# Small inputs laid out for their use, sample attention in transposed form, and the sample's up columns queued with PSUM banks of their own

## The diff under test

The host lays out x (`xpT`, `xsT`), the cached k and v, the states and the parameters as the kernel uses them, and gets the state outputs in the layout in which they lie on the chip. x for layer 0 is loaded with a cast straight into `xT`. The gMLP weights of both layers are masked once. Prompt attention scores are exponentiated 1024 wide in place of 512. The sample's attention is tile 8 of the common loop, after tile 3; its product with v gives features on the partitions, with the sum of weights from a matrix of ones. A sample column of the up projection runs after the prompt's, out of a queue; its state is premultiplied on GpSimd and added there. Semaphore waits that TensorE has already passed are dropped.

```diff
     def take(self, s, n, freed):
-        if s[-1] == "S" and self.bank_hole is not None:
-            b = self.bank_hole
-            self.bank_hole = None
+        if s[0] in ("gate", "br", "up") and s[1] == 0 and s[-1] in ("S", "AB") and not (s[0] == "up" and s[3] % 11 > 7):
+            free = [6, 7] if s[-1] == "S" else [0, 2, 4]
         else:
-            b = self.bank_next
...
+            free = range(0, 8, 2) if n == 2 else range(8)
+        b = min(free, key=lambda i: max(self.bank_at[i:i + n]))

     def steps_mixer(self, g, l):
...
+        if l > 0:
+            o += [("tr", g, l, 0, t) for t in T[:4]]
...
+        else:
+            o += [("fm", g, l, "q", c, "A") for c in range(4)] + [("fm", g, l, "k", 0, "A")]
...
-        if g == 0:
-            at += [[("sa0", g, l)], [("sa1", g, l)], [("spv", g, l)], [("atr", g, l, 8)]]
+        at, A = [], self.att_tiles(g)          # [0, 1, 2, 3, 8, 4, 5, 6, 7] for g == 0
+        for n in range(len(A) + 2):
+            if n < len(A):
+                at.append([("as", g, l, A[n])])
+            if 0 <= n - 1 < len(A):
+                at.append([("pv", g, l, A[n - 1])])
+            if 0 <= n - 2 < len(A) and A[n - 2] < 8:
+                at.append([("atr", g, l, A[n - 2])])

     def steps_up(self, g, l, hf):
-            for p in P:
-                o += col(j, "a", p)
-            o, states = o + states, []
+            o += col(j, "a", "AB") + sample(j - 1, 2)
             for jj, p in late:
                 o += self.glu(g, l, jj, p)
-            for p in P:
-                o += col(j, "g", p)
-            late = [(j, p) for p in P]
+            o += col(j, "g", "AB") + sample(j - 1, 2)
+            late = [(j, "AB")]

     def steps_down(self, g, l, hf, late):
+        if hf == 1 and l == L - 1 and g + 1 < NG:
+            o += [("xt", g + 1, "A"), ("xt", g + 1, "B")]
...
-                elif g + 1 < NG:
-                    o += [("tr", g + 1, 0, 0, t - 1)] if 1 <= t < 8 else []

     def pe(self, e):          # prompt scores: both heads' groups in one pair of banks
+                for ci in ...:
+                    u = s + (ci,)
+                    b, before = self.take(u, 2, ("act_exp", u))
...
+            elif k == "pv":   # sample
+                for gI in range(2):
+                    lo, hi = gI * 64, gI * 64 + 64
+                    e.matmul(ps[lo:hi, b, :], lhsT=self.vaug[:, 8, gI, 0:64], rhs=P[:, 2 + gI, :], start=True, stop=False)
+                for gI in range(2):
+                    e.matmul(ps[lo:hi, b + 1, :], lhsT=self.ones[:], rhs=P[:, 2 + gI, :], start=True, stop=False)
...
+                for q in range(16):
+                    for gI in range(2):
+                        r = e.matmul(ps[lo:hi, b, :].rearrange("p (h q t) -> p h q t", h=4, q=16)[:, :, q, :],
+                                     lhsT=self.vc[q // 8][:, q % 8, lo:hi], rhs=P[:, gI, q * 32:(q + 1) * 32],
+                                     start=False, stop=(q == 15))
-            elif k == "fsts":
-                for i in range(2 * nj):
-                    r = e.transpose(ps[0:32, b, i * 128:(i + 1) * 128], self.fcl_s[:, pc % 2, i, :], self.identf[:])
-            elif k == "sffn":
-                for c in range(2 * UP_PIECES[pc][3]):
-                    r = e.transpose(ps[:, b, c * 32:(c + 1) * 32], self.ld[0:32, h + c * 128:h + (c + 1) * 128], self.identf[0:32, 0:32])

     def act(self, e):
-                    for gI in range(2):
-                        e.activation(self.tb[:, (t % 2) * 4 + gI * 2 + ci, :], ps[:, self.bank[u], :], AF.Exp,
-                                     scale=0.125).then_inc(*sg("act_exp").up(u))
+                    e.activation(self.tb[:, n:n + 2, :].rearrange("p a b -> p (a b)"), self.pss(self.bank[u], 1024), AF.Exp,
                                   scale=0.125).then_inc(*sg("act_exp").up(u))

     def dve(self, e):         # a sample column of the up projection
                     e.scalar_tensor_tensor(c[:, :, 1:8], P[:, :, 0:7], w1, c[:, :, 1:8], ALU.mult, ALU.add).then_inc(*sg("dve_tap1").up(s))
-                    e.scalar_tensor_tensor(c[:, :, 0:1], cy[:, :, 1:2], w1, c[:, :, 0:1], ALU.mult, ALU.add).then_inc(*sg("dve_tap2").up(s))
                     e.wait_ge(*sg("dve_tap1").at(s))
                     e.scalar_tensor_tensor(c[:, :, 2:8], P[:, :, 0:6], w0, c[:, :, 2:8], ALU.mult, ALU.add).then_inc(*sg("dve_tap0").up(s))
-                    e.scalar_tensor_tensor(c[:, :, 0:2], cy[:, :, 0:2], w0, c[:, :, 0:2], ALU.mult, ALU.add).then_inc(*sg("dve_tapc").up(s))

     def pool(self, e):
+            if k == "xt":
+                if g > 0:
+                    e.wait_ge(*sg("pe_up").at(("up", g - 1, L - 1, 21, "g", p)))
+                e.dma_start(out=self.xT[:, :, t0:t0 + n], in_=self.xsT if p == "S" else self.xpT[g, t0 // 512]
+                            ).then_inc(*dm("xt" + p).up(s))
+            elif k == "se":
+                e.tensor_tensor(se, st, self.p_sw(l, 0, j0, nj, 32), ALU.mult)
+                e.tensor_tensor(se1, st[:, :, :, 1:32:2], self.p_sw(l, 1, j0, nj, 16), ALU.mult).then_inc(*sg("pool_st").up(s))
+                e.tensor_tensor(se[:, :, :, 0:32:2], se[:, :, :, 0:32:2], se1, ALU.add).then_inc(*sg("pool_se").up(s))
+            elif k == "cy" and s[-1] == "S":
+                e.tensor_tensor(c, c, self.se[:, pc % 2, i, :].rearrange("p (s r) -> p s r", r=2), ALU.add
+                                ).then_inc(*sg("pool_cy").up(s))
```

More of the change, by code:

```diff
@@ L22 @@
 SLOT_EL = 4096
+UP_ORDER = tuple(h + j for _, _, j0, nj in UP_PIECES for h in (0, 22) for j in range(j0, j0 + nj))
+NPRM = 212
 NSLOT = 3
@@ L208, in y16, with new @@
         return self.wide(4 if t == 8 else t % 4)
+    def new(self, e, waits):
+        seen, out = self.seen.setdefault(e, {}), []
+        for sem, n in waits:
+            if seen.get(sem.name, 0) < n:
+                seen[sem.name] = n
+                out.append((sem, n))
+        return out
     def wide(self, i):
@@ L248, in take @@
     def take(self, s, n, freed):
-        if s[-1] == "S" and self.bank_hole is not None:
-            b = self.bank_hole
-            self.bank_hole = None
-        else:
-            b = self.bank_next
[L254 to L259, removed]
-        before = []
[L261 to L264, removed]
+        if s[0] in ("gate", "br", "up") and s[1] == 0 and s[-1] in ("S", "AB") and not (s[0] == "up" and s[3] % 11 > 7):
+            free = [6, 7] if s[-1] == "S" else [0, 2, 4]
+        else:
+            free = range(0, 8, 2) if n == 2 else range(8)
+        b = min(free, key=lambda i: max(self.bank_at[i:i + n]))
+        before = []
+        for i in range(b, b + n):
+            if self.bank_user[i] is not None and self.bank_user[i] not in before:
+                before.append(self.bank_user[i])
+            self.bank_user[i] = freed
+            self.bank_at[i] = self.bank_no
+        self.bank_no += 1
         self.bank[s] = b
@@ L371, in glu, with s_cols, sample @@
         return [("silu", g, l, j, p), ("prod", g, l, j, p)]
+    def s_cols(self, g, l, hf):
+        out = []
+        for j in range(hf * 11, hf * 11 + 11):
+            out += [[("up", g, l, j, "a", "S"), ("cy", g, l, j, "a", "S")],
+                    [("up", g, l, j, "g", "S"), ("cy", g, l, j, "g", "S")]]
+        return out if g == 0 else []
     def steps_up(self, g, l, hf):
-        o, T, P = [], self.tiles(g), self.pts(g)
-        T2, P2 = self.rest(g)
+        o, T = [], self.tiles(g)
+        T2 = self.rest(g)[0]
         J = list(range(hf * 11, hf * 11 + 11))
+        S = self.s_cols(g, l, hf)
         def col(j, w, p):
             return [("up", g, l, j, w, p), ("cy", g, l, j, w, p)]
+        done = []
+        def sample(j, n):
+            out, G = [], done[:]
+            while S and n and S[0][0][3] <= j:
+                c = S.pop(0)
+                out += c
+                n -= 1
+                if c[0][4] == "g":
+                    done.append(c[0][3])
+            for jj in G:
+                done.remove(jj)
+                out += self.glu(g, l, jj, "S")
+                if jj % 11 in (1, 3, 5, 7, 9, 10):
+                    out += [("fsts", g, l, 6 * hf + (jj % 11) // 2)]
+            return out
         if g == 0:
-            o += [("sffn", g, l, 6 * hf), ("sffl", g, l, 6 * hf + 2)]
+            o += [("se", g, l, 6 * hf), ("sffl", g, l, 6 * hf + 2)]
         if hf == 0:
@@ L389, in steps_up @@
             o += self.glu(g, l, J[0], "A")
[L390 to L395, removed]
+            for j in J[:2]:
+                for w in ("a", "g"):
+                    o += col(j, w, "B")
+            o += self.glu(g, l, J[0], "B")
+            late = [(J[1], "A"), (J[1], "B")]
         else:
             for w in ("a", "g"):
-                for p in P:
-                    o += col(J[0], w, p)
-            for p in P:
[L401 to L406, removed]
+                o += col(J[0], w, "AB")
+            o += col(J[1], "a", "AB") + sample(J[0], 1)
```

(111 more changed lines are left out.)

723 lines of the change are left out of this document (244 added, 479 removed).

## The program it belongs to

```python
h = x @ w_in[l]                    # q | k | v | gu | gv | sb | sc | sh
attn = swa_attend(q, k, v, window=128, ALiBi bias, per-head sinks)   # sample: 128 cached k/v rows + 8 new
gv = layer_norm(gv); sv = tril(ws) @ gv + bs; gm = gu * sv           # chunks of 128 (sample: 8)
scv = sb * causal_dwconv(sc * sh, mixconv_w, past)
gates = sigmoid(x @ w_gate + b_gate)
mix = (gates0*(attn @ p_attn) + gates1*(gm @ p_gmlp) + gates2*(scv @ p_conv)) @ w_o
x = layer_norm(ALPHA * x + mix)
up = causal_dwconv(x @ w_up, conv_w, past) + b;  a, g = split(up)
x = layer_norm(ALPHA * x + (silu(g) * a) @ w_down)
# outputs: x, new k/v windows, last two rows of both convolutions, normalised gv of the sample
```

## Baseline

| | |
|---|---|
| time, median of 3 | 4421.53 us |
| the three times | 4420.4, 4421.53, 4444.31 us |
| span of the profiled execution, slowest core (core 1) | 4450.1 us |
| spans of the 8 cores | 4401.6 to 4450.1 us |
| PE busy | 4210.1 us (95%), 22842 matmuls |
| DVE busy | 2720.7 us (61%) |
| ACT busy | 1854.0 us (42%) |
| POOL busy | 968.9 us (22%) |
| chain that ended last | PE 79%, DVE 10%, issue 6%, ACT 3%, DMA 1% |

### Profiler output for the unedited kernel

The page is one execution under the profiler, slowest core; times in us unless marked ns, Lnnn a source line. Parts: engine busy times, 40 slices in busy tenths (PEclk is TensorE's granted clock), DMA queues, the critical chain, the costliest instruction groups (busy, mean ns, idle before and its releaser), DMA issues.

```text
span 4450.1 us, 73369 instructions; the slowest of 8 cores (4401.6 to 4450.1 us)
## 1 busy us (share of the span) xinstructions
PE 4210.1 (95%) x22842; PEld 2019.1 (45%) x22842; DVE 2720.7 (61%) x3609; ACT 1854.0 (42%) x3377; POOL 968.9 (22%) x1246
## 2 busy tenths in 40 slices
PE   6899999899999999989999999999999999999998
PEld 3444444444444444444444444444444444444444
DVE  2636775646776655764756646665656747666657
ACT  3224554324454234542534326442545326342444
POOL 1001431101430005310342004210142005310053
PEclk9888998799999999999999999999999999999999
DMA  8557565357455322113234122212234122212221
GB/s 151 124 113 145 123 126 114 66 136 153 117 135 161 94 102 90 55 48 104 100 103 143 62 97 91 74 48 75 105 107 128 65 95 92 80 41 82 96 88 63
DMA packets 114530, 443.93 MB, mean 100 GB/s; under 512 B 21386, under 2 KB 31154, under 8 KB 91058
## 3 DMA queue, kind: packets, MB, share of 16 engines
q0 software_dynamic: 65552, 295.98, 26.2%
q1 hardware_dynamic: 33346, 71.94, 5.5%
q10 hardware_dynamic: 15264, 71.31, 4.3%
HBM read 429.55 MB, written 95.62 MB: 118 GB/s over the span
## 4 chain that ended last, share of the span: by engine, by line
PE 79%; DVE 10%; issue 6%; ACT 3%; DMA 1%; DVEq 0%; ACTq 0%; SPq 0%; POOL 0%; POOLq 0%
PE ps L654 51%; PE ps L824 14%; PE ps L678 8%; PE ps L807 2%; DVE x_tok L1212 1%; DVE tw L1509 1%; DVE tb L1278 1%; PE ps L700 1%; DVE x_tok L1489 1%; PE ps L627 1%; DVE tw L1325 1%; DVE gvst L1311 1%; ACT tb L988 1%; PE ps L690 1%; PE ps L735 1%
## 5 line engine op out<-in xcount | busy, mean ns | idle before, releaser
L654 PE MATMUL ps<-xT,wr 128*128 128x512 bf16 (+1 forms) x12816 | 2683.7, 367 | 98.8 <-ACT xT L953 37.7
L654 PEld LDWEIGHTS ps<-xT,wr 128*128 128x128 bf16 x12816 | 1209.1, 99 | 1477.2 <-issue 258.1
L1088 ACT ACTIVATE tw<-ps,prm 128x1024 f32<-128x1024 f32 (+1 forms) x448 | 459.6, 1027 | 635.9 <-PE ps L654 633.1
L1509 DVE SCALAR_TENSOR_TENSOR tw<-ps,prm,tw 128x1023 f32<-128x1023 f32 (+1 forms) x448 | 471.5, 1052 | 290.5 <-ACT fcl L1104 134.7
L824 PE MATMUL ps<-ar 128*128 128x512 bf16 x2904 | 637.9, 380 | 4.2 <-DVE tw L1511 4.1
L1058 ACT ACTIVATE tb<-ps,prm 128x1024 bf16<-128x1024 f32 (+1 forms) x200 | 216.5, 1083 | 724.9 <-PE ps L654 722.8
L1511 DVE SCALAR_TENSOR_TENSOR tw<-ps,prm,tw 128x1022 f32<-128x1022 f32 (+1 forms) x448 | 471.9, 1053 | 49.0 <-DVE tw L1509 2.8
L1620 POOL TENSOR_TENSOR ar<-tw 128x1024 bf16<-128x1024 f32 (+1 forms) x224 | 423.7, 1894 | 352.8 <-ACT tw L1119 199.1
L1577 POOL DMA_DIRECT2D wr<-wscr x198 | 110.2, 557 | 1528.2 <-PE ps L678 712.5
L824 PEld LDWEIGHTS ps<-ar 128*128 128x128 bf16 x2904 | 282.6, 98 | 338.1 <-issue 7.6
L1450 DVE TENSOR_TENSOR tw<-ps,tb 128x1024 f32<-128x1024 f32 (+1 forms) x136 | 158.0, 1162 | 392.6 <-PE ps L678 392.4
(11 more groups left out here) (165 smaller groups left out, 3234.9 us busy)
## 6 DMA issues: line engine op xcount, KB each, us to landing
wr<-wscr POOLq DMA_DIRECT2D x108, 1024.0 KB, 5.3
wr<-wscr POOLq DMA_DIRECT2D x72, 768.0 KB, 4.8
wr<-wpk POOLq DMA_DIRECT2D x36, 1024.0 KB, 11.7
wscr<-wr ACTq DMA_DIRECT2D x36, 1024.0 KB, 9.4
wr<-wpk POOLq DMA_DIRECT2D x24, 768.0 KB, 9.2
wscr<-wr ACTq DMA_DIRECT2D x24, 768.0 KB, 7.5
ar<-wdscr POOLq DMA_DIRECT2D x12, 1536.0 KB, 9.2
x_tok<-xp SPq DMA_DIRECT2D x32, 512.0 KB, 5.3
```

What stands on the lines that cost most here:

```text
L654: r = e.matmul(ps[:, b + h // 512, 0:m], lhsT=W[:, kc, c0:c0 + 128], rhs=self.xT[:, kc, t0 + h:t0 + h + m], start=(kc == 0), stop=(kc == 7))
L1088: e.activation(c, P, AF.Identity, bias=self.p_fcb(l, col), scale=self.p_fcw(l, 2, col)).then_inc(*sg("act_up").up(s))
L1509: e.scalar_tensor_tensor(c[:, 1:n], P[:, 0:n - 1], w1, c[:, 1:n], ALU.mult, ALU.add).then_inc(*sg("dve_tap1").up(s))
```

## On the chip

The kernel now needs 3.1% less time.

The changed kernel takes 4300.88 us, the median of its five runs, where the kernel before takes 4421.53 us: 120.65 us less, a quotient of 0.973. The ratio estimated from the undisturbed runs is 0.9687, with a 95% interval of 0.962 to 0.9755. The changed kernel's times lie between 4297.03 and 4316.36 us then, so differences of a few us are read from the stages and not from the time of the whole.

The account below looks back on a forecast made before the run. The prediction took TensorE, busy 95% of the span, as the bound: 60 + 35 + 12 + 8 - 10 = 105 us off 4421.5, so 4316 us, range 4270 to 4372.

Parts of the forecast that it names:

- 60 of work: Work leaving TensorE: about 17 us of x transposes, 43 us of f32 transposes of states, sample attention product and gMLP weights.
- 45 of waits: Waits ending: 35 us behind the sample, 12 us at start-up, 8 us behind the xT copy, less 10 us for moved waits.
- The bound: Whole kernel: TensorE, busy 95% of the span, bounds it, so whatever leaves its queue shortens the end.
- Waits behind the sample: First chunk: 36.3 us for PSUM banks held by sample up columns, 14.2 us for sample attention rows; 35 us expected back.
- The shorter VectorE chain: Sample's up projection: four VectorE taps cut to two and the last transpose gone, counted within the 35 us of waits back.
- x at the start: Loading x for layer 0 straight into place: 17 us of transposes, 12 us of start-up, 8 us behind the copy.
- the transposes of x: Ahead of layer 0: 264 transposes of 79 ns leave TensorE, 21 us, of which about 17 us count.
- the start-up: Kernel start: q products begin near 27 us, not 39.3, with x and weights loaded straight into place; 12 us.
- the wait behind the copy of the transposes: TensorE's 37.0 us of waits behind the copy into xT: layer 0's share, some 8 us, goes.
- Waits that move: 10 us taken off the gain for three bank pairs in place of four and GpSimd in the sample chain.
- The way to the other side: Up columns stall 2 us per pair, x loads arrive late at three chunk starts: 130 us given back, 4445 us; slower 0.03.

## Review

### Why the prediction came out: two errors that cancelled

The prediction took 105 us off, 60 of work and 45 of waits, and expected 4316 us; the kernel took 4300.88 us, 120.65 less. That the sum came so near is in part luck: the loading of x was worth 15 to 17 us in the whole and not 37, and waits of 20.0 us that the sum had not counted went.

**The bound.** The prediction took TensorE as the bound and counted its work one for one. That holds nearly in full: with the 176 small f32 transposes of the up projection's states put back, fed from data that lay ready and read by nobody, the slowest core took 22.7 us more and the median core 19.3, for 23.4 us of TensorE time. On core 5, whose mean clock was 0.99 in both profiles, TensorE's busy time fell from 4153.7 to 4089.7 us, 64 us, where 60 had been forecast; its idle time fell from 247.9 to 204.9 us, 43 us, where the terms for waits came to 45. The Trainium skill ("TensorE: Matmul & The Clock Gate", Part 4: PE-mode transpose) gives about 275 ns for a 128x128 bf16 transpose in one kernel's context. The bf16 ones of that size took 224 ns on average in the trace of before, and the 88 f32 ones of the state outputs 273 ns. But that is the length of one: those 88 together kept the engine busy for 13.5 us, 153 ns each, and it is this smaller figure that came back in the time.

**The main cause.** TensorE, which bounds the kernel, has less to do and waits less for PSUM banks, most of both in the first chunk, which carries the sample tokens. That chunk lost 98 us on core 5 (first kv product of the second chunk at 1355.5 us before, 1257.7 us after), of the 107 us that the core lost in all (it was the fastest of the eight before and the second slowest after, so it shows less than the 120.65 us of the whole). Over half of it is the sample's part of the up projection: the four up stages of that chunk (output, up and first half of the down projection, in two layers) fell from 576.6 to 522.4 us in the median core. With the transposes put back they were at 541.3 us, so the transposes are worth 18.9 us; with the order of the sample's columns and the PSUM banks both as before they were at 556.5 us, so these two are worth 34.1 us. The rest is the mixers of that chunk (302.8 to 272.2 us), the stretch between the layers (10.9 us on core 5, 7.1 us of it a wait for VectorE to spread the small gMLP weights), and the loading of x.

**Waits behind the sample.** The forecast was 35 of 50 us back: 36.3 us in which a sample column of the up projection held a PSUM bank, and 14.2 us of waiting for the sample's attention rows. The first went to 10.5 us, with those at the down projections, and the second to nothing: 40 us. Queue and banks turned out to be two remedies for one thing: up stages 518.0 us with the queue and round robin banks, 529.6 us with own banks and the old order, 522.4 us with both. The shorter VectorE chain, named as a part of the cause, is next to none: with queue and banks put back and the chain short, the wait was back at 33.3 us.

**The step that failed: x at the start.** The prediction put 17 us on the transposes of x, 12 us on the start-up and 8 us on the wait behind the copy of the transposes, 37 us. With the old loading put back alone the kernel took 4315.4 us, 14.5 us more (17.0 in the median core). The transposes were sized about right: the three starts of later chunks took 15.2 us longer with them. The other two terms were too large. At the start the first products did come early, at 21.1 us in place of 39.3, earlier even than the forecast 27. But they need only the first half of x; TensorE then stood for 13.5 us until the second half had landed, at 45.4 us. The first kv product came 4 to 6 us earlier than in the kernel before (8.6 us earlier than with the old loading put back), not 12. Both kernels must bring x and two pieces of weights before it, which reads as a start set by bytes; no run changed the order of the loads. And the waits behind the copy fell from 37.0 us (20 waits) to 34.1 (17) only, 3 us where 8 were forecast; with the old loading back they were 37.2 us.

**What was left out.** Waits of 7.3 us for the sample's masked scores, 8.5 us for the gMLP weights and 4.2 us for the sample's convolution input were seen in the trace and not counted, and all three went. This hid the error in x.

**Waits that move.** The prediction took off 10 us for waits that move and named two places: the prompt's columns get three pairs of PSUM banks in place of four, and GpSimd joins the sample's chain. The pairs cost next to nothing: with all four pairs back by round robin the merge with the gates took the same 276.2 us and the up stages 4.4 us less. Small new waits came with the attention score matmuls (0.8 us before, 9.0 after). The loss was in the mixer, by the other half of the new bank choice, the pair least recently handed out: with round robin throughout the kernel took 4278 to 4281 us, 20 us less, and its two mixers 252.5 us in place of 272.2. About half of that was waits (49.9 to 40.4 us idle), the other half lower clock after them: granted clock 0.92 and 0.89 in the two mixers as changed, 0.96 and 0.94 with round robin. The longest two of these waits were for a pair that a weighted sum of v still held, because VectorE had the convolution to do first. The Trainium skill ("TensorE: Matmul & The Clock Gate", HAM oscillation) says that a wait that is long enough sends TensorE back to half clock. This trace agrees: 24 matmuls took 4.06 us in a run and 6.63 us after 4.57 us of waiting, and the granted clock over those 6.63 us began at 0.50, 1.2 GHz.

**The way to the other side.** The prediction feared 2 us of stall for every pair of up columns and late loads of x at three chunk starts, 130 us. Neither came: the four up stages had 16.0 us of idle time in all, and at the three later chunk starts TensorE of core 5 was busy throughout (60.0, 55.3 and 55.3 us).

**What stays open.** The sample's attention in the common loop was not put back alone; its part of the mixers is only the rest of their stages. No run changed only which pair the mixer's projections get. Of the gain of x's loading, 23.8 us in the stages that it touches against 17.0 us in the whole, the difference is not explained.

### What to carry to other kernels

On a kernel whose TensorE is busy 95% of the span, small transposes cost nearly all of their busy time (19 to 23 us of 23.4 here), however short they look beside the matmuls; have the host lay out what it can. Look at who still reads a PSUM bank before handing it out: one whose reader stands in a long queue can be the oldest and still be taken, and plain round robin did better here by 20 us. A narrow column that follows a wide one should either come later or have a bank of its own; one of the two was enough here, and coming later was the better one (518.0 against 529.6 us). An early load brings forward only the products for which all of the operand is there.

### What the runs showed of the hardware

- A wait of TensorE cost more than its length: of the 19.7 us that the two mixers lost to the bank choice, 9.5 were idle time and the rest were the same matmuls at a lower granted clock, 0.50 (1.2 GHz) right behind waits of 4.6 and 4.8 us.
- The two score matmuls of 64 rows, issued in one go into two banks, kept TensorE busy for 39.0 us in 240 instructions, against 44.9 us when each had its own bank and its own wait; but TensorE waited 9.0 us ahead of them in place of 0.8.
- With round robin in the mixer alone, and so two counters for the same banks, a gain of 18.9 us in the mixers shrank to 8.5 us in the median core, 9 us of it lost at three stage borders, and the slowest core gained next to nothing (4294.8 and 4300.2 us against 4300.9): spans of 4274.9 to 4298.6 us on one chip.
